# The first modulation product in four column groups with a folding product, and mLSTM gates with a chunk of a head on each partition

### What is the reference?

```python
c_act = jax.nn.silu(c)                       # c (1, 2048)
mod = (c_act @ ada_w[l] + ada_b[l])[:, None, :]   # ada_w (2048, 12288)
sh1, sc1, g1, sh2, sc2, g2 = jnp.split(mod, 6, axis=-1)
h = rmsnorm(x, mix_norm_g[l]) * (1 + sc1) + sh1
z = h @ w_in[l]                              # mi, mf: the last 8 columns
att = dsa_attention(...)
hm = mlstm(mq, mk, mv, mi + mlstm_i_b[l], mf + mlstm_f_b[l])   # 4 heads, 2048 positions
...
# in mlstm, for each chunk; b: cumulated log-sigmoid of the forget gate; m: carried maximum
b = lax.cumsum(lf, axis=2)
dmat = b[..., :, None] - b[..., None, :] + ib[..., None, :]
m_inter = b + m[..., None]
m_j = jnp.maximum(m_inter, dmat.max(-1))
w_inter = jnp.exp(m_inter - m_j)
sc = qk * jnp.exp(dmat - m_j[..., None])
h = num / jnp.maximum(jnp.abs(den), jnp.exp(-m_j))[..., None]
g = b_last[..., None] - b + ib
m_new = jnp.maximum(b_last + m, g.max(-1))
w_old = jnp.exp(b_last + m - m_new)
w_s = jnp.exp(g - m_new[..., None])
```

### What was edited?

The modulation matmuls have a 32-column stationary operand (the silu column repeated) and write one of four 32-row bands of the accumulator, by k modulo 4. ScalarE copies the 128x512 partial rows, and one more matmul, with a column that has a one in rows 0, 32, 64 and 96, adds the four bands; VectorE adds that to the bias row. TensorE waits for that copy, and folds, before it goes on to the next block. The accumulator has eight banks. The loops are unrolled.
The gates are laid out as 64 rows (chunk, head) by 128 positions. Sums and maxima are first taken within a chunk; the chunk ends are turned into one row on one partition, carried across chunks there with four short scans, and turned back into two columns, which enter the large operations as per-partition scalars or biases. A is turned back to 4x2048 by 16 transposes and one copy. The declarations of semaphores and tiles and, in the gates, the waits and the lines removed are left out here; the removed ones stand in the listing above.

```diff
+        s32=sb("silu_c_wide", [128, KD, 32])
+        pick=sb("group_rows", [128, 1])
+        parts=sb("partial_rows", [128, 2, N])
+        acc=ctx.enter_context(nc.psum_tensor("mod_mod_acc", [128, 8, 512], F32))
...
             sp.dma_start(row[:], ada_b[:, 0:2*D]).then_inc(b_loaded, 16)
             for j in range(SLOTS):
                 sp.dma_start(w[:, j], w_view[:, :, j*N:(j+1)*N]).then_inc(w_loaded[j], 16)
-            with sp.Fori(1, NB//SLOTS) as g:
-                for j in range(SLOTS):
-                    sp.wait_ge(w_used, g*SLOTS+(j-SLOTS+1))
-                    sp.dma_start(w[:, j], w_view[:, :, bass.ds(g*(SLOTS*N)+j*N, N)]).then_inc(w_loaded[j], 16)
-            sp.wait_ge(acc_free, NB+SLOTS)
+            for n in range(SLOTS, NB):
+                sp.wait_ge(summed, n-SLOTS+1)
+                sp.dma_start(w[:, n%SLOTS], w_view[:, :, n*N:(n+1)*N]).then_inc(w_loaded[n%SLOTS], 16)
+            sp.wait_ge(acc_free, NB)
             sp.dma_start(mod[:, 0:2*D], row[:]).then_inc(mod_stored, 16)
             sp.wait_ge(mod_stored, 16)
...
             nc.scalar.preload_act_table_set(LN_EXP)
             act.wait_ge(c_loaded, 16)
             nc.scalar.activation(e_col[:], c_col[:], ACT.Exp, scale=-1.0).then_inc(c_exp, 1)
+            for n in range(NB):
+                act.wait_ge(summed, n+1)
+                if n>=2: act.wait_ge(w_used, n-1)
+                nc.scalar.copy(parts[:, n%2], acc[:, n%4]).then_inc(copied, 1)
...
+            nc.vector.memset(pick[:], 0.0).then_inc(picked, 1)
+            dve.wait_ge(picked, 1)
+            for q in range(4): nc.vector.memset(pick[q*32:q*32+1], 1.0).then_inc(picked, 1)
             dve.wait_ge(c_exp, 1)
             nc.vector.tensor_scalar_add(e_col[:], e_col[:], 1.0).then_inc(c_step, 1)
             dve.wait_ge(c_step, 1)
             nc.vector.reciprocal(e_col[:], e_col[:]).then_inc(c_step, 1)
             dve.wait_ge(c_step, 2)
             nc.vector.tensor_tensor(s_col[:], e_col[:], c_col[:], ALU.mult).then_inc(c_step, 1)
+            dve.wait_ge(c_step, 3)
+            nc.vector.tensor_copy(s32[:], s_col[:].rearrange("p (k o) -> p k o", o=1).to_broadcast([128, KD,
+                    32])).then_inc(widened, 1)
             dve.wait_ge(b_loaded, 16)
-            dve.sem_inc(acc_free, SLOTS)
-            with dve.Fori(0, NB//SLOTS) as g:
-                for j in range(SLOTS):
-                    dve.wait_ge(w_used, g*SLOTS+(j+1))
-                    nc.vector.tensor_tensor(row[:, bass.ds(g*(SLOTS*N)+j*N, N)], acc[0:1, j],
-                            row[:, bass.ds(g*(SLOTS*N)+j*N, N)], ALU.add).then_inc(acc_free, 1)
+            for n in range(NB):
+                dve.wait_ge(w_used, n+1)
+                nc.vector.tensor_tensor(row[:, n*N:(n+1)*N], acc[0:1, 4+n%4], row[:, n*N:(n+1)*N],
+                        ALU.add).then_inc(acc_free, 1)
...
-            pe.wait_ge(c_step, 3)
-            with pe.Fori(0, NB//SLOTS) as g:
-                for j in range(SLOTS):
-                    pe.wait_ge(w_loaded[j], g*16+16)
-                    pe.wait_ge(acc_free, g*SLOTS+(j+1))
-                    for k in range(KD):
-                        mm=nc.tensor.matmul(acc[0:1, j], s_col[:, k:k+1], w[:, j, k], start=(k==0), stop=(k==KD-1))
-                    mm.then_inc(w_used, 1)
+            pe.wait_ge(widened, 1)
+            pe.wait_ge(picked, 5)
+            def fold(n):
+                pe.wait_ge(copied, n+1)
+                if n>=4: pe.wait_ge(acc_free, n-3)
+                nc.tensor.matmul(acc[0:1, 4+n%4], pick[:], parts[:, n%2], start=True, stop=True).then_inc(w_used, 1)
+            for n in range(NB):
+                pe.wait_ge(w_loaded[n%SLOTS], n//SLOTS*16+16)
+                if n>=4: pe.wait_ge(copied, n-3)
+                for k in range(KD):
+                    q=k%4
+                    mm=nc.tensor.matmul(acc[q*32:(q+1)*32, n%4], s32[:, k], w[:, n%SLOTS, k], start=(k<4),
+                            stop=(k>=KD-4))
+                mm.then_inc(summed, 1)
+                fold(n)
...
+                nc.tensor.transpose(ps[0:R, 0, 0:C], flat(gf[:]), ident[:]).then_inc(turned, 1)
+                nc.tensor.transpose(ps[0:R, 1, 0:C], flat(gi[:]), ident[:]).then_inc(turned, 1)
+                nc.tensor.transpose(ps[0:1, 2, 0:R], b[:, C-1:C], ident[0:R, 0:R])
+                nc.tensor.transpose(ps[0:1, 2, R:2*R], top[:, C-1:C], ident[0:R, 0:R]).then_inc(ends_turned, 1)
+                for q in range(2): t=nc.tensor.transpose(ps[0:R, 3, q:q+1], flat(mp[:, q]), ident[0:1, 0:1])
+                t.then_inc(cols_turned, 1)
+                nc.tensor.transpose(ps[:, 4, 0:R], Ac[:], ident[0:R, 0:R]).then_inc(A_turned, 1)
...
+                    t=nc.tensor.transpose(ps[0:NH, c//4, (c%4)*128:(c%4)*128+128], AT[:, c*NH:(c+1)*NH], ident[:])
+                t.then_inc(A_rows, 1)
...
+                for q, r in enumerate((a, win, en, ws)): nc.tensor.transpose(ps[:, 5, q*R:(q+1)*R], r[:],
+                        ident[0:R, 0:R])
+                nc.tensor.matmul(ps[:, 6, 0:R], unit[:], flat(Wo[:]), start=True, stop=True).then_inc(cols_ps, 1)
             @block.scalar
...
+                nc.scalar.activation(E[:], ps[0:R, 0, 0:C], ACT.Abs).then_inc(logged, 1)
+                nc.scalar.activation(E[:], E[:], ACT.Exp, scale=-1.0).then_inc(logged, 1)
+                nc.scalar.activation(L[:], E[:], ACT.Ln, bias=1.0).then_inc(logged, 1)
...
+                nc.scalar.activation(ws[:], a[:], ACT.Exp, bias=mcol[:, 1:2]).then_inc(exp_done, 1)
+                nc.scalar.activation(win[:], Ac[:], ACT.Exp, scale=-1.0, bias=mcol[:, 0:1]).then_inc(exp_done, 1)
+                nc.scalar.activation(en[:], bA[:], ACT.Exp, scale=-1.0).then_inc(exp_done, 1)
             @block.vector
+                V=nc.vector
+                wide=lambda k: bias[:, k*NH:(k+1)*NH].rearrange("p (o h) -> p o h", o=1).to_broadcast([128, NC, NH])
+                V.tensor_tensor(gf[:], zg[:, :, NH:2*NH], wide(1), ALU.add).then_inc(biased, 1)
+                V.tensor_tensor(gi[:], zg[:, :, 0:NH], wide(0), ALU.add).then_inc(biased, 1)
+                V.scalar_tensor_tensor(out=L[:], in0=ps[0:R, 0, 0:C], scalar=0.0, in1=L[:], op0=ALU.min,
...
+                V.tensor_tensor_scan(b[:], none[:], L[:], 0.0, ALU.add, ALU.add).then_inc(v, 1)
...
+                V.tensor_tensor(a[:], ps[0:R, 1, 0:C], b[:], ALU.subtract).then_inc(v, 1)
+                V.tensor_tensor_scan(top[:], none[:], a[:], -3e38, ALU.add, ALU.max).then_inc(v, 1)
+                V.memset(step[:, 0], 0.0).then_inc(v, 1)
+                V.memset(mp[:, 0, 0], 0.0).then_inc(v, 1)
+                V.tensor_copy(flat(step[:])[:, NH:R], ps[0:1, 2, 0:R-NH]).then_inc(v, 1)
...
+                ends=ps[0:1, 2, R:2*R].rearrange("p (c h) -> p c h", h=NH)
+                for h in range(NH): V.tensor_tensor_scan(Ae[:, :, h], step[:, :, h], ends[:, :, h], 0.0, ALU.add,
+                        ALU.max).then_inc(v, 1)
...
+                V.tensor_tensor(mp[:, 0, 1:NC], Ae[:, 0:NC-1], step[:, 1:NC], ALU.add).then_inc(rows_ready, 1)
+                V.tensor_scalar(mp[:, 1], Ae[:], -1.0, None, ALU.mult).then_inc(rows_ready, 1)
+                V.tensor_tensor(Wo[:], mp[:, 0], Ae[:], ALU.subtract).then_inc(rows_ready, 1)
+                V.tensor_copy(mcol[:], ps[0:R, 3, 0:2]).then_inc(cols_ready, 1)
+                V.tensor_scalar(Ac[:], top[:], mcol[:, 0:1], None, ALU.max).then_inc(A_made, 1)
+                V.tensor_tensor(bA[:], b[:], Ac[:], ALU.add).then_inc(A_made, 1)
+                V.tensor_copy(AT[:], ps[:, 4, 0:R]).then_inc(AT_ready, 1)
+                V.tensor_copy(A[:], ps[0:NH, 0:4].rearrange("h b n -> h (b n)")).then_inc(cdone, 1)
...
+                V.tensor_copy(gcols[:].rearrange("p q c h -> p (q c h)"), ps[:, 5, 0:4*R]).then_inc(cdone, 1)
+                V.tensor_copy(flat(wold[:]), ps[:, 6, 0:R]).then_inc(cdone, 1)
...
+                    nc.vector.scalar_tensor_tensor(out=Cst[:, h], in0=Cst[:, h], scalar=wold[:, bass.ds(c, 1), h],
...
```

More of the change, by code:

```diff
@@ L65, in modulation @@
         row=sb("mod_row", [1, 2*D])
-        acc=ctx.enter_context(nc.psum_tensor("mod_mod_acc", [128, SLOTS, 512], F32))
+        s32=sb("silu_c_wide", [128, KD, 32])
+        pick=sb("group_rows", [128, 1])
+        parts=sb("partial_rows", [128, 2, N])
+        acc=ctx.enter_context(nc.psum_tensor("mod_mod_acc", [128, 8, 512], F32))
+        picked=sem("group_rows_made")
+        widened=sem("silu_c_widened")
+        summed=sem("k_steps_done")
+        copied=sem("partial_rows_copied")
         c_loaded=sem("c_loaded")
@@ L347, in mlstm @@
         gcols=sb("gate_cols", [128, 4, NC, NH])
-        wold=sb("wold", [128, NH, NC])
+        wold=sb("wold", [128, NC, NH])
         gbc=sb("norm_g_rows", [128, NH*DV])
@@ L353, in mlstm @@
             gsem=semaphores(nc, gctx, "mlg")
+            R=NC*NH
             zg=gsb("gates_in", [128, NC, 8])
[L355 to L368, removed]
+            bias=gsb("gate_bias", [128, 8])
```

(144 more changed lines are left out.)

### What does the profiler show before the change?

One profiled execution on the slowest core, in us unless ns is written; L12 is line 12 of the kernel. 1 busy time (PEld: TensorE's weight loads), 2 busy tenths in 40 slices (PEclk: granted clock), 3 DMA queues, 4 the chain that ended last, 5 costly groups with the idle time before them and its releaser, 6 DMA issues. The chain is left out here.

```text
span 6393.0 us, 72372 instructions
## 1 busy us (share of the span) xinstructions
PE 5932.6 (93%) x23539; PEld 2899.3 (45%) x23539; DVE 2321.4 (36%) x5654; ACT 1187.8 (19%) x2717; POOL 1208.7 (19%) x1181
## 2 busy tenths in 40 slices
PE   7998999999999899999678999996999999999992
PEld 1554555554554466666553444443333333333331
DVE  0301478787888443343471222222111111111112
ACT  0402111111211133333351111111010100010102
POOL 0000000000000588988200000001111111111110
PEclk9999999999999999999798999998999999999996
DMA  6523333323332322222155111115776567887676
GB/s 252 173 73 119 129 112 118 111 96 119 103 96 96 97 86 89 86 85 88 61 166 195 61 71 74 58 71 217 267 254 239 199 205 260 317 317 270 241 262 263
DMA packets 314592, 990.13 MB, mean 155 GB/s; under 512 B 35096, under 2 KB 136318, under 8 KB 263198
## 3 DMA queue, kind: packets, MB, share of 16 engines
q1 hardware_dynamic: 267568, 822.72, 35.2%
q0 software_dynamic: 42544, 157.05, 8.8%
q10 hardware_dynamic: 4160, 6.91, 0.3%
HBM read 825.88 MB, written 160.71 MB: 154 GB/s over the span
## 5 line engine op out<-in xcount | busy, mean ns | idle before, releaser
L1054 PE MATMUL idx_ps<-w_in_ring,idx_hT_tiles 128*128 128x440 f32 x3328 | 1251.0, 535 | 0.0
L2089 PE MATMUL ex_ps<-ex_w_gate_up,ex_xT 128*64 128x512 f32 x5248 | 1159.2, 598 | 33.9 <-DMA ex_w_gate_up<-in_w_gate_up_dram 31.7
L1722 PE MATMUL op_ps<-op_w_out,op_yT 128*128 128x512 f32 x2048 | 902.6, 595 | 12.0 <-issue 10.3
L1054 PEld LDWEIGHTS idx_ps<-w_in_ring,idx_hT_tiles 128*128 128x128 f32 x3328 | 625.1, 190 | 613.9 <-issue 613.2
L2089 PEld LDWEIGHTS ex_ps<-ex_w_gate_up,ex_xT 128*64 128x64 f32 x5248 | 371.4, 138 | 760.6 <-issue 704.3
L1143 DVE TENSOR_SCALAR_CACHE_REDUCE idx_equal<-idx_isc,idx_threshold_bits 128x384 bf16<-128x384 f32 (+13 forms) x434 | 642.0, 1479 | 15.5
L2105 PE MATMUL ex_ps<-ex_w_down,ex_actT 128*64 128x512 f32 x2624 | 583.7, 597 | 5.2 <-issue 3.2
L1722 PEld LDWEIGHTS op_ps<-op_w_out,op_yT 128*128 128x128 f32 x2048 | 381.5, 191 | 455.0 <-issue 453.1
L2158 DVE TENSOR_TENSOR ex_gate_sig<-ex_ps,ex_sigmoid 128x256 f32<-128x256 f32 x82 | 34.8, 425 | 1110.3 <-ACT ex_sigmoid L2129 1110.3
L1275 POOL TENSOR_SCALAR att_ada_w_ring<-att_ada_w_ring,silu_c 128x512 f32<-128x512 f32 x256 | 397.6, 1562 | 42.7 <-DMA att_ada_w_ring<-in_ada_w_dram 38.3
L312 PE MATMUL in_acc<-in_w_in_ring,in_hT 128*128 128x420 f32 x1024 | 366.2, 519 | 3.1 <-DMA in_w_in_ring<-in_w_in_dram 3.1
(11 more groups left out here) (329 smaller groups left out, 5439.4 us busy)
## 6 DMA issues: line engine op xcount, KB each, us to landing
ex_w_gate_up<-in_w_gate_up_dram SPq DMA_DIRECT2D x256, 1024.0 KB, 12.0
ex_w_down<-in_w_down_dram SPq DMA_DIRECT2D x128, 1024.0 KB, 8.0
idx_hT_tiles<-h_tiles SPq DMA_DIRECT2D x106, 1024.0 KB, 5.2
att_ada_w_ring<-in_ada_w_dram POOLq DMA_DIRECT2D x128, 512.0 KB, 4.0
mod_ada_w_ring<-in_ada_w_dram SPq DMA_DIRECT2D x8, 4096.0 KB, 25.1
z<-idx_z_stage SPq DMA_DIRECT2D x104, 220.0 KB, 5.3
w_in_ring<-in_w_in_dram SPq DMA_DIRECT2D x6, 3520.0 KB, 14.3
in_w_in_ring<-in_x_dram SPq DMA_DIRECT2D x16, 1024.0 KB, 7.8
```

The costliest lines, as they stand in the source:

```text
L1054: t=nc.tensor.matmul(ps[:, Z_BANK+j, 0:ZN2], hT[:, j, k], wz[:, cb%2, k], start=(k==0), stop=(k==KD-1))
L1722: m=nc.tensor.matmul(ps[:, n], yT[:, j, k], w[:, k, n*512:(n+1)*512], start=(k==0), stop=(k==KD-1))
L2089: m=nc.tensor.matmul(ps[g*64:(g+1)*64, GU].rearrange("p (u c) -> p u c", u=2), xT[:, j, k, h*64:(h+1)*64], w[:, :, g], start=(k==0), stop= ...
```

### What were the times without the change?

| | |
|---|---|
| median of 3 runs | 6383.81 us (6381.46 to 6387.14) |
| profiled execution | 6394.77 us, span 6393.0 us |
| PE (matmul) busy | 5932.6 us (93%) |
| DVE, ACT, POOL busy | 36%, 19%, 19% |
| granted clock, mean | 0.965 |
| modulation | first load issued at 1.62 us, row stored from 131.20 us |
| gates of mLSTM | table load at 3102.65 us, last copy at 3155.49 us for 0.21 us |

### Faster or slower?

New time over old: 0.992, so faster.

The changed kernel took 6338.91 us (median of four executions, 6320.4 to 6342.49) against 6383.82 us before: a ratio of 0.992, 95% interval 0.9907 to 0.9933. The profiled execution is the fastest of the four, 6320.4 us with a span of 6318.7. The profiled execution of the kernel before, 6394.77 us, lies above all four of its timed ones (6381.46 to 6387.14). So the two profiles lie 74 us apart, the medians 45.

The account below looks back on a forecast made before the run. The prediction took modulation and the gates as uncovered serial chains, with transfers setting modulation's pace after the change. From 6383.8 us it subtracted 32 for modulation and 29 for the gates, giving 6323 us, range 6308 to 6340.

Parts of the forecast that it names:

- gain forecast 32 us: Modulation stage: with four overlapping column groups the transfers set the pace, ending at 99 us in place of 131.2.
- the 99 forecast: Modulation stage: transfers end near 91 us, the work behind the last block follows, and the stage ends at 99 us.
- 7 to 10 were forecast: Modulation, behind the last block: its products, the ScalarE copy, the fold and the addition, estimated at 7 to 10 us.
- two column groups overlap: Expert product in two groups: 0.22 us busy per record against 0.44 in modulation; even two-fold overlap gives 6.9 us a block.
- The strongest way to slower: Modulation: serial column groups, about 3 us waits, 1.2 GHz, 30 us a block; about 6485 us; chance of slower 0.02.
- gain forecast 29 us: mLSTM gates: operations on 64 partitions fall to 0.2 to 0.4 us, so the gates end near 3127 instead of 3155.7.
- 17 to 19 us: mLSTM gates: time counted from the inputs' arrival by 3108.7 to the end near 3127.
- forecast 61 us less: Whole kernel: modulation's 32 us and the gates' 29 us both taken from 6383.8, giving 6323 us.
- the range given: Whole kernel: 6308 to 6340 us around the predicted 6323 us.

### Why was the prediction right in direction and size, and where the sum was off?

**The main cause.** The two rebuilt stages are serial pieces of the kernel, and both became shorter: modulation from 133.2 us to 102.7 (from first transfer to the input projection's first), the gates from 54.2 to 20.1, in sum 64.6 us. Each was also shown alone. With the new modulation and the old gates the kernel took 33.1 us less (6351.2 against 6384.3), with the old modulation and the new gates 37.2 us less (6347.1). Both together took 45, 62 and 47 us less in three sets of executions (6338.9, 6322.3 and 6335.0 us, against medians of before between 6382.1 and 6384.3). That is less each time than the 70.3 us to which the two halves alone add up.

**Modulation: gain forecast 32 us, measured 30.6. Right.** The argument was that the matmuls set the pace before (13.7 us a block) and the transfers would after (10.8 us a block, last block near 91 us). The changed trace has TensorE waiting for a transfer before its last block, whose products begin at 92.82 us, and the row ready at 100.6 against the 99 forecast. Nearly all of that miss is the later arrival; what comes behind it took 7.8 us (7 to 10 were forecast). That the transfers set the pace was tested: with half the bytes and the same matmuls the input projection started at 57.6 us in place of 103.5. That four bands were more than was needed was tested too: with two bands a block's products take 7.06 us, still under the time a block needs to arrive, and the start moved by only 0.8 to 1.4 us. The prediction had read off the kernel before that two column groups overlap: the expert product, in two groups, had 0.22 us of busy time per record, the modulation product, in one, 0.44. That held, and went on to four: a block took 3.63 us at full clock against 13.7 in one group, 3.8 times faster. The Trainium skill says as much, "TensorEngine Tiling (Array Packing)", Theoretical Speedup: up to four times where the stationary side is at most 32 wide; the trace agrees. In this kernel the pauses take part of it back: in the changed stage TensorE is idle for some microseconds before each block and the granted clock falls to 1.2 GHz for part of the time (mean 0.76 to 0.89 by stretch, 1.00 before), so that the last block's products take 5.34 us. The Trainium skill describes such a pattern in "TensorE: Matmul & The Clock Gate", HAM oscillation: where the products of a slice are shorter than the wait for the next slice, the clock drops again in every round. The trace agrees that it drops again and again, though here, after the first block, the products are longer than the wait before them: seven of the eight blocks took 4.94 to 6.34 us, and one, behind the shortest wait (2.77 us, the others 3.19 to 5.48), took 3.64. It costs nothing for seven blocks, since TensorE waits for data behind them, and an estimated 1.7 us (5.34 - 3.63) for the last.

**The strongest way to slower did not occur.** It needed column groups that run one after another and a block of 30 us. Its true parts are the wait of each block for its copy and the drop of the clock in the pauses; both stay hidden behind the transfers except in the last block.

**Gates: gain forecast 29 us, measured 34. The time of the new layout was sized too large.** The inputs were there 5.9 us after the stage began, as forecast (6.0), but behind them I counted 17 to 19 us and the trace has 13.1 (3068.58 to 3081.70). The 16 transposes of A took 3.57 us and not 5; the operations on 64 partitions took 0.15 to 0.42 us each, and the crossings between engines some 0.05 to 0.15 us. The one large piece that stayed in the old layout, the 4x2048 copy, took 2.28 us as forecast. With it, the transposes are 5.9 of the 13.1 us.

**Sum: forecast 61 us less, the stages give 64.6, the first median shows 45.** The step that failed is an unspoken one: that the stages which the change does not touch take the same time. They do not. The mLSTM chunks took between 201.6 and 221.1 us in eight profiled executions of six kernels with the same instructions there, in the order of their mean granted clock (0.93 down to 0.83), attention between 956.6 and 968.3, the experts (routing unchanged) between 1908.4 and 1917.9. From the shortest to the longest of these mLSTM stretches TensorE's busy time grew by 19.4 us, and the stretch by 19.5. The medians of the changed kernel's three sets lie 17 us apart, with nothing altered; those of the kernel before only 2 us. The time lay within the range given, near its upper edge. The forecast 6323 us is met by the second set (6322.3) and missed by 12 and 16 us by the others; that one set meets it is luck.

**What stays open** is why some 10 us are given back. Over all 14 executions of the changed kernel the median is 6330.1 us, some 54 us less than before (6383.8 over 22), so about 11 us of the 64.6 are missing. One or two of them may lie in the profile of before: the old modulation took 133.2 us there and 130.8 in the other profiled execution that has it. Theories that place the rest just behind one half of the change fell: with the new modulation alone, input projection to attention took 2959.5 us against 2968.6; with the new gates alone, mLSTM chunks and output projection took 1225.7 us against 1233.0. What remains is chance or the pair, and the times speak against chance alone. An estimate of the untouched rest is each median less the two touched stages as profiled (the old modulation at 132.0, the mean of its two). It is 6198 us before (22 executions), 6194 with the new modulation alone, 6196 with the new gates alone, but 6216, 6199 and 6212 in the three sets with both, and 6206 with both and only two bands. The two longest mLSTM executions (217.9 and 221.1 us) also had both. One of the four sets with both shows nothing, though, and no run shows how the pair would lower the clock there.

### What carries over to other kernels?

Before splitting a product over column groups, read in the same stretch when the transfers end. Here they stopped at about 90 us of a 131 us stage. One block's products, copy, fold and addition must still come behind them (7.8 us), so by estimate some 33 us at most were to be had, of which 30.6 came; two column groups came within 1.4 us of that. A recurrence on few partitions and long rows is worth cutting into chunks spread over partitions, with a short serial pass across the chunk ends: a 4x2048 scan of 4.41 us became 0.42 us on 64x128 plus 0.44 us for the ends of all four heads. And when the gain forecast is a per cent or less of a long kernel, check the sum by stages in the trace and not by the end time alone: here one untouched stage, with TensorE busy about three quarters of the time, differed by 19.5 us between executions, a third of the 61 us forecast. Test the parts together as well as alone, as the two halves here gave 70 us alone and 45 to 62 together.

### What did the runs show of the hardware that was not expected?

- The same stage, instruction for instruction, took 201.6 us at a mean granted clock of 0.93 and 221.1 us at 0.83. It keeps TensorE busy about three quarters of the time (149 to 169 us). The indexer, with TensorE busy 98.9% and a clock of 1.00, took 1454.0 to 1454.3 us in every execution.
- With shorter pauses the clock stayed higher. With half the bytes the modulation stage ran at 1.00 from 18 to 54 us, in rounds of 5.17 us. The full-size stage, with waits of 2.8 to 5.5 us before its blocks in the first profiled execution, ran at 0.76 to 0.89 there. With two bands and waits of at most 2.1 us it ran at 0.88 to 1.00 from 34 us on.
- The old modulation stage followed the arrival of its first block: 133.2 us with the first product at 17.86 us, 130.8 with it at 15.88.
